# Convolution-branch gates moved into the sample attention stage, and sample sums split by column halves

**Trace summary.** One profiled execution on the slowest core, in us unless ns is written; L12 is line 12 of the kernel. 1 busy time (PEld: TensorE's weight loads), 2 busy tenths in 40 slices (PEclk: granted clock), 3 DMA queues, 4 the chain that ended last, 5 costly groups with the idle time before them and its releaser, 6 DMA issues.

```text
span 1471.5 us, 14856 instructions
## 1 busy us (share of the span) xinstructions
PE 1379.6 (94%) x5843; PEld 868.6 (59%) x5843; DVE 364.4 (25%) x1004; ACT 214.7 (15%) x530; POOL 110.4 (8%) x171
## 2 busy tenths in 40 slices
PE   7999999999899957999999999999999999999963
PEld 4777567777666544677777775445444444444421
DVE  1030003010767825101111112542211111111108
ACT  1001000000578702200000000010100000000001
POOL 1000001020400101000000000003000000000022
PEclk9999999999899958589999999999999999999986
DMA  9963315432210164491120005350199999999532
GB/s 272 102 119 72 124 44 166 94 97 72 83 57 2 54 179 136 143 253 39 81 86 0 0 1 193 125 200 14 51 385 352 331 326 348 332 327 345 185 121 100
DMA packets 121348, 221.17 MB, mean 150 GB/s; under 512 B 19232, under 2 KB 58976, under 8 KB 121125
## 3 DMA queue, kind: packets, MB, share of 16 engines
q1 hardware_dynamic: 106950, 181.79, 36.9%
q0 software_dynamic: 14336, 38.52, 10.1%
HBM read 194.41 MB, written 24.27 MB: 149 GB/s over the span
## 4 chain that ended last, share of the span: by engine, by line
PE 88%; DVE 4%; DMA 3%; SPq 2%; issue 1%; ACT 1%; POOL 0%; POOLq 0%; DVEq 0%; ACTq 0%
PE ps L939 35%; PE ps L1351 15%; PE ps L553 9%; PE ps L1363 7%; PE ps L989 4%; PE ps L1069 3%; PE ps L1104 2%; PE ps L1080 2%; PE ps L1213 2%; PE ps L1026 1%; DMA arena<-cache_nsa_kv_dram 1%; PE ps L1345 1%; PE ps L1174 1%; PE ps L1199 1%; DMA arena<-c_pick_dram 1%
## 5 line engine op out<-in xcount | busy, mean ns | idle before, releaser
L939 PE MATMUL ps<-arena 128*128 128x288 f32 x2080 | 511.2, 409 | 0.6 <-DVE arena L1912 0.6
L939 PEld LDWEIGHTS ps<-arena 128*128 128x128 f32 x2080 | 397.4, 191 | 110.8 <-DVE arena L1912 0.7
L1351 PE MATMUL ps<-arena 128*128 128x512 f32 x512 | 225.0, 592 | 1.9 <-DVE arena L2126 1.9
L1351 PEld LDWEIGHTS ps<-arena 128*128 128x128 f32 x512 | 95.9, 190 | 116.6 <-issue 116.6
L553 PE MATMUL ps<-arena 128*128 128x512 f32 (+3 forms) x456 | 151.1, 543 | 1.9 <-DVE arena L2088 1.7
L553 PEld LDWEIGHTS ps<-arena 128*128 128x128 f32 (+1 forms) x456 | 66.9, 172 | 81.8 <-issue 80.5
L1363 PE MATMUL ps<-arena 128*128 128x512 f32 x256 | 112.6, 593 | 0.9 <-DVE arena L2129 0.9
L1363 PEld LDWEIGHTS ps<-arena 128*128 128x128 f32 x256 | 47.5, 190 | 55.2 <-issue 54.0
L989 PE MATMUL ps<-arena 128*128 128x384 f32 (+1 forms) x192 | 63.9, 494 | 0.0
L1069 PE MATMUL ps<-arena 64*128 64x256 f32 (+4 forms) x288 | 56.2, 450 | 4.4 <-DVE arena L1818 2.7
L1818 DVE CUSTOM_DVE_ANT_0 arena<-ps,arena 128x31 f32<-128x31 f32 (+4 forms) x144 | 52.8, 406 | 10.7 <-PE ps L1080 6.2
(11 more groups left out here) (238 smaller groups left out, 881.1 us busy)
## 6 DMA issues: line engine op xcount, KB each, us to landing
arena<-expert_w_gate_dram SPq DMA_DIRECT2D x16, 2048.0 KB, 9.4
arena<-expert_w_up_dram SPq DMA_DIRECT2D x16, 2048.0 KB, 8.7
arena<-expert_w_down_dram SPq DMA_DIRECT2D x16, 2048.0 KB, 9.8
arena<-w_in_dram SPq DMA_DIRECT2D x12, 1024.0 KB, 11.0
arena<-w_in_dram SPq DMA_DIRECT2D x7, 1536.0 KB, 7.7
y_d<-arena POOLq DMA_DIRECT2D x16, 512.0 KB, 8.3
arena<-w_in_dram SPq DMA_DIRECT2D x3, 2048.0 KB, 14.8
arena<-cache_dil_w_dram SPq DMA_DIRECT2D x22, 256.0 KB, 3.3
```

The source lines that it names most:

```text
L939: mm = nc.tensor.matmul(bank(n, b)[:, 0:HALF], lhs(k), rhs[:, k, b * HALF:(b + 1) * HALF], start=(k == 0), stop=(k == chunks - 1))
L1351: mm = nc.tensor.matmul(ps[:, 2 + j, :], xgT[s][:, k, :], w[:, k, :], start=(k == 0), stop=(k == KC - 1))
```

**Old kernel.**

- median of 3 runs: 1466.64 us (1465.17 to 1468.86)
- the profiled execution: 1473.74 us, span 1471.5 us
- PE, PEld, DVE, ACT busy: 1379.6, 868.6, 364.4, 214.7 us
- mean granted TensorE clock: 0.954
- sample attention with the last pairs' rest: 513.64 to 630.16 us
- branch stage: 630.16 to 895.90 us

**Computes.**

```python
z = x @ w_in                        # all mixers' inputs, and 3 x 1024 merge gates
y_conv = B * conv3(C * h)                       # branch 0, 512 wide
y_dil  = dilated attention, 3 groups x 4 heads   # branch 1, 256 wide
y_nsa  = compressed + selected + window attention # branch 2, 512 wide
g = sigmoid(z[merge_gate])                      # three gates of width 1024
m = g[0] * (y_conv @ w_bc) + g[1] * (y_dil @ w_bd) + g[2] * (y_nsa @ w_bn)
mix = m @ w_out ;  x = LN1(alpha * x + mix)
x = LN2(alpha * x + MoE(x) + sigmoid(x @ ple_gate) * (p @ ple_proj))
```

**Modification.** All of branch 0 (gate and product) leaves `later_tasks()` and is cut into 32 pieces, `early_product(x)`: for chunk `c`, two halves of the gate (8 matmuls of 128x288 each) and then two halves of the product (4 each). ACT takes the gate halves with a sigmoid straight into `mT`, DVE multiplies the product halves onto them; they use PSUM banks 2 and 3, so the sample scores keep two banks in place of four. Pieces 0 and 1 stand among the last pair's steps, the other 30 in a list `SAMPLE_STEPS` that TensorE, ACT, DVE and SP now all follow. The weights of a chunk (512 KB and 256 KB, rows of 512 B) come by `load_early` into two buffers. To make room, the keys have two buffers in place of three, the values four in place of eight, the probabilities two in place of three; all dilated values go by POOL's queue. A fill of turned keys is emptied by DVE and ACT in turn. The keys of sequences 0 and 1 are no longer turned among the last pair's steps. The `snsa` sums take the probabilities as the stationary operand (64 columns) and the 128 value columns as the moving one, the two sequences in the two halves of the array's columns; their result is token-major, and so each has a `turn_sums` too. `load_gates` brings two thirds as much, and the four pieces have buffers of their own.

```diff
+N_EARLY = 4 * KC
...
+def sample_steps():
+    steps = []
+    left = list(range(2, N_EARLY))
...
+    for n in range(4):
+        for b in range(2):
+            with_early(("keys", n, b))
+    with_early(("scores", 0, 0))
+    with_early(("scores", 1, 0))
+    with_early(("turn", 0, 0))
+    with_early(("scores", 2, 0))
+    with_early(("sums", 0, 0), ("keys", 4, 0))
+    with_early(("turn", 1, 0), ("turn_sums", 0, 0), ("keys", 4, 1))
+    with_early(("sums", 1, 0), ("turn", 2, 0), ("keys", 5, 0))
+    with_early(("turn_sums", 1, 0), ("sums", 2, 0), ("keys", 5, 1))
...
+    with_early(("scores", 3, 0))
+    with_early(("scores", 4, 0))
+    with_early(("turn", 3, 0))
+    with_early(("scores", 5, 0))
+    with_early(("sums", 3, 0), ("turn", 4, 0))
+    with_early(("turn_sums", 3, 0), ("sums", 4, 0), ("turn", 5, 0))
+    with_early(("turn_sums", 4, 0), ("sums", 5, 0))
+    with_early(("turn_sums", 5, 0))
+    while left:
+        early()
...
-        for b in range(3):
+        for b in (1, 2):
             t += [("gate", (c, b)), ("branch", (c, b))]
...
+        new_nsa_v = [view(o, 256) for o in (14336, 14592, 48640, 35480)]
+        sum_rows = [view(43000 + 256 * i, 256) for i in range(2)]
...
+        k_cache = [view(o, 1792) for o in (46336, 35832)]
...
+        dil_v_cache = [view(o, 1280) for o in (26616, 27896, 29176, 48896)]
+        nsa_v_cache = [view(o, 512) for o in (48128, 37624, 38136, 40952)]
...
+        early_gate = [view(30712 + 1536 * i, KC, P) for i in range(2)]
+        early_conv = [view(31736 + 1536 * i, 4, P) for i in range(2)]
...
+            def load_early(c):
+                if c >= 2:
+                    sp.wait_ge(early_filled, 4 * (c - 1))
+                sp.dma_start(early_gate[c % 2], A["w_in"][0, :, MERGE0 + P * c:MERGE0 + P * (c + 1)]
+                             .rearrange("(k p) c -> p k c", p=P)).then_inc(early_w_in[c % 2], 16)
+                sp.dma_start(early_conv[c % 2], A["w_branch_conv"][0, :, P * c:P * (c + 1)]
+                             .rearrange("(k p) c -> p k c", p=P)).then_inc(early_w_in[c % 2], 16)
...
             sp.wait_ge(turned, pair_turned(N_PAIRS - 3))
             load_keys(0)
+            sp.wait_ge(turned, pair_turned(N_PAIRS - 2))
             load_keys(1)
...
             sp.wait_ge(keys_kept, 1)
...
+            sp.wait_ge(turned, pair_turned(N_PAIRS - 1))
+            load_keys(2)
+            for n in range(2):
                 load_nsa_values(n)
...
+            load_keys(3)
+            for n in range(2, 4):
                 load_nsa_values(n)
...
+            for kind, a, b in SAMPLE_STEPS:
+                if kind == "early" and a % 4 == 3 and a // 4 + 2 < KC:
+                    load_early(a // 4 + 2)
+                elif kind == "scores" and a in (1, 2):
+                    load_keys(a + 3)
+                elif kind == "keys" and b == 1 and 4 <= a < 6:
+                    load_keys(a + 2)
+                elif kind == "turn_sums" and a in (1, 2):
+                    sp.wait_ge(summed, a + 1)
+                    for n in (2 * a + 2, 2 * a + 3):
+                        load_nsa_values(n)
...
-                            mm = nc.tensor.matmul(dst[:, 64 * n2:64 * n2 + 64], vals,
-                                                  pT_u[0:w, x, 64 * n2:64 * n2 + 64], start=(x == first), stop=(x == final))
+                            mm = nc.tensor.matmul(dst[64 * n2:64 * n2 + 64, 0:P], pT_u[0:w, x, 64 * n2:64 * n2 + 64], vals,
+                                                  start=(x == first), stop=(x == final))
...
+            def early_product(x):
+                c, branch, b = x // 4, x % 4 // 2, x % 2
+                dst = ps[:, 2 + b, 0:HALF]
+                if branch:
+                    pe.wait_ge(early_act, 2 * c + b + 1)
+                    lhs, rhs, chunks = early_conv[c % 2], yconvT, 4
+                else:
+                    pe.wait_ge(early_w_in[c % 2], 32 * (c // 2 + 1))
+                    if c:
+                        pe.wait_ge(early_dve, 2 * c - 1 + b)
+                    lhs, rhs, chunks = early_gate[c % 2], xT, KC
+                for k in range(chunks):
+                    mm = nc.tensor.matmul(dst, lhs[:, k, :], rhs[:, k, b * HALF:(b + 1) * HALF],
+                                          start=(k == 0), stop=(k == chunks - 1))
+                mm.then_inc(early_filled, 1)
...
+            def early_gate_taken(x):
+                c, b = x // 4, x % 2
+                act.wait_ge(early_filled, x + 1)
+                nc.scalar.activation(mT[:, c, b * HALF:(b + 1) * HALF], ps[:, 2 + b, 0:HALF], ACT.Sigmoid).then_inc(early_act, 1)
...
+            def early_gated(x):
+                c, b = x // 4, x % 2
+                dve.wait_ge(early_filled, x + 1)
+                part = mT[:, c, b * HALF:(b + 1) * HALF]
+                v.tensor_tensor(part, part, ps[:, 2 + b, 0:HALF], ALU.mult).then_inc(early_dve, 1)
```

More of the change, by code:

```diff
@@ L226, in turned_pairs, with early, with_early @@
     return pairs + ([step - 1] if N_DIL < step <= N_PAIRS else [])
-def begins_half(u):
-    return u < len(UNITS) and UNITS[u][0] == "sdil"
+N_EARLY = 4 * KC
+def sample_steps():
+    steps = []
+    left = list(range(2, N_EARLY))
+    def early():
+        steps.append(("early", left.pop(0), 0))
+    def with_early(*few):
+        steps.extend(few)
+        early()
[10 more added lines that the diff above has]
+    with_early(("turn_sums", 1, 0), ("sums", 2, 0), ("keys", 5, 1))
+    with_early(("turn_sums", 2, 0), ("keys", 6, 0))
+    with_early(("keys", 6, 1))
+    with_early(("keys", 7, 0))
+    with_early(("keys", 7, 1))
+    with_early(("scores", 3, 0))
[7 more added lines that the diff above has]
+    while left:
+        early()
+    return steps
+SAMPLE_STEPS = sample_steps()
 def fill_plan():
@@ L237, in fill_plan @@
     for step in range(N_PAIRS + 1):
[L238 to L250, removed]
+        fills += [("pair", v, f) for part in range(3) for v in turned_pairs(step) for f in pair_part(v, part)]
+    for kind, a, b in SAMPLE_STEPS:
+        if kind == "keys":
+            fills += [("keys", a, 2 * b), ("keys", a, 2 * b + 1)]
+        elif kind == "turn":
+            fills += [("probs", a, f) for f in range((len(key_tiles(UNITS[a])) + 3) // 4)]
+        elif kind == "turn_sums":
+            fills.append(("sums", a, 0))
     return fills
@@ L1246, in _ @@
             sum_part(N_PAIRS, 2)
-            turn_keys(2)
-            turn_keys(3)
             pe.wait_ge(queries_built, 1)
-            pe.wait_ge(pair_read, 6 * N_PAIRS)
             pe.wait_ge(pair_out, N_PAIRS)
-            for u in range(len(UNITS) + 3):
-                if u < len(UNITS) and not begins_half(u):
-                    scores(u)
-                if 2 <= u < len(UNITS) + 2:
-                    turn(u - 2)
-                if u >= 3:
-                    sums(u - 3)
-                if begins_half(u):
-                    for n in range(4, 8) if u else ():
-                        turn_keys(n)
-                    scores(u)
-                if u >= 4 and UNITS[u - 4][0] == "sdil":
-                    turn_sums(u - 4)
+            for kind, a, b in SAMPLE_STEPS:
+                if kind == "keys":
+                    turn_keys(a, b)
+                elif kind == "scores":
+                    scores(a)
+                elif kind == "turn":
+                    turn(a)
+                elif kind == "sums":
+                    sums(a)
+                elif kind == "turn_sums":
+                    turn_sums(a)
+                else:
+                    early_product(a)
+            pe.wait_ge(early_dve, 2 * KC)
             pe.wait_ge(out_read, len(UNITS))
@@ L1532, in take_part, with take_keys @@
                         take_pair(v, f)
+            def take_keys(n, f):
+                m = fill_at["keys", n, f]
+                act.wait_ge(turned, m + 1)
+                dst = cache_key_rows(n, f)
+                nc.scalar.copy(dst, turn_bank(m)[:, 0:2 * dst.shape[2]].rearrange("p (r c) -> p r c", r=2)).then_inc(act_turned, 1)
             def exponentials(u):
```

290 lines of the change are left out of this document (130 added, 160 removed).

**Forecast.** TensorE was taken as the bound, slowed in the sample stage by key waits and a low clock. Stage 179.1 us (149.7 matmuls, 29.4 waits) plus branch stage 171.9 gave 351.0 against 382.3, hence 1435.3 us; range 1413 to 1456.

**After the run.** Run time went down by 1.7%.

| | before | after |
|---|---|---|
| median | 1466.28 us (1465.17 to 1468.86, 4 runs) | 1443.79 us (1442.72 to 1444.95, 4 runs) |
| the profiled execution | 1473.74 us | 1443.43 us, span 1441.6 us |
| sample stage, with the pieces in the changed kernel | 116.5 us | 177.8 us |
| branch stage | 265.7 us | 171.3 us |
| both together | 382.3 us | 349.1 us |

The ratio of the times is 0.983, 95% interval 0.980 to 0.985: 22.5 us less. The forecast said 31.3 less, 1435.3 us, with a range of 1413 to 1456.

What follows compares the result with a forecast made beforehand.

Steps and rivals of the forecast that it cites:

- The branch stage: Gap-free stage behind the sample stage: 192 of 544 matmuls leave, 93.8 us; 352 stay, 171.9 us.
- The merged stage: Sample attention with the moved pieces and the last pair's rest: 149.7 us of matmuls plus 29.4 of waits, 179.1 us.
- The `snsa` sums: Sample-stage sums in the new operand shape: 1.8 us each, 7.2 for four, up to 17.8 at today's 4.45 each.
- The wait at piece 8: TensorE waits once, about 10 us, for chunk 2's weights, behind 26 us of issuing on SP's queue.
- that for keys 3: TensorE waits 1 us in the merged stage because the keys of sequence 3 also come late.
- the six turnings: TensorE waits for DVE's scaling before each of six `turn` steps of the probabilities: 10.4 us in all.
- What the tables cost: Eight more function-table loads on ACT, 10.3 us, costed at nothing; without cover up to 10 us.
- The clock: Work at the lower level behind the 10 us stand, and shorter falls at the sums: 3 us.
- I take the saving off the median: Final step: 31.3 us, summed against one profiled execution, taken off the median of 1466.6 us, giving 1435.3 us.
- neither covered: Rival: SP's queue is quicker or handovers cost half; 10 to 17 us less, 1422 us; chance 0.18.
- nor larger: Rival: tables on the path, every chunk's weights late, or `snsa` sums no faster; 1446 to 1458 us; chance 0.17.
- stay at the lower clock: Rival: handover gaps keep TensorE at 1.2 GHz through the merged stage; all of it about 1575 us; chance 0.04.

Runs made afterwards that it cites:

- kernel with both edits: Changed kernel with chunk 2's and 3's weights issued earlier on SP's queue and the probability scaling earlier on VectorE: 1411.10 us; repeated on another chip, 1412.66 us.
- the repeated one: Changed kernel with no edit, profiled again on the same chip as the other experiments: 1444.66 us, ratio 0.983 to the kernel before.
- the repeated profile: Kernel before with no edit, profiled again: median 1469.11 us, profiled execution 1468.18 us.
- The sums alone: Kernel before with only the new `snsa` sums by column halves, each followed by its turning, no pieces moved: 1447.52 us; second time 1451.16 us.

**Why the forecast came out as it did.**

**The branch stage**: right. 0.4885 us for each of 352 matmuls gave 171.9 us; it took 171.3, without a gap. In two profiles of the faster kernels TensorE waits 0.5 to 0.6 us there for branch weights, which the prediction had as covered by 2 us.

**The merged stage**: right as a sum, 179.1 us forecast and 177.8 measured, though 181.7 and 181.9 in the two later profiles. The kernel with both edits shows its parts apart: without the long waits the stage takes 149.7 us. That this is the number that the prediction had for its matmuls is chance: PE is busy for 146.9 us of it and the rest are short waits, so the matmuls were put some 3 us too high. With its 3 us for the clock the prediction had 152.7 us of busy time and 26.4 of waits; the first profile has 152.2 and 25.5, the repeated one 155.6 and 26.0.

**The terms.** The `snsa` sums take 2.34 us, not 1.8, and the scores 2.45 and 1.37, not 2.3 and 1.1; the keys went faster, 15.6 us for all eight sequences in the kernel with both edits, not 18.5. The wait at piece 8 was 10.7 us (forecast 10), that for keys 3 was 2.8 to 3.1 (1), the six turnings 9.5 (10.4), one by one 1.22, 1.92, 1.67, 1.22, 1.82, 1.67 against 1.3, 2.0, 1.9, 1.3, 2.0, 1.9. What the tables cost (forecast 0) is at most about 3 us and can't be told from nothing. The clock was the term with the least behind it, 3 us. Against the 146.9 us of the kernel with both edits, PE's busy time is 5.3 us longer in the first profile of the changed kernel and 8.7 in the repeated one, so this term was put at a half to a third. That the stage came out within 1.3 us in the first profile is luck in part: matmuls put too high and a clock put too low cancel.

**The step that made the number too low** is "I take the saving off the median", with the sum made against one profiled execution. That execution was 7.1 us over the median, and the prediction said so, but it didn't ask in which stage. Beside the repeated profile, 3.5 us of it lay in the sample stage, 116.5 us against 113.0 (4.4 lay ahead of the stage, and the part behind was 2.6 shorter), so 382.3 was a long "before" of the two stages: against 378.6, the same forecast of 351.0 gives 27.6 us. The changed kernel's own 352.7 and 353.2 us take off 2 more. With 25.9 us between the stages of the repeated pair, most of the size is accounted for. The result's own 22.5 is lower because its four runs of the kernel before were faster than most: their median is 1466.28 us, and beside the experiments 7 to 19 runs on each of four chips have medians of 1469.4 to 1471.0. Against the kernel before on the same chip the changed one took 25.9 us less (1470.5 and 1444.7) and 25.2 (1470.0 and 1444.8). The interval of the result, 0.980 to 0.985, allows 21 to 29 us.

**What the sum did not see.** It put the new sums at 10.6 us between its two bounds and let the whole of the rest come from filled waits. The experiments give another picture. The sums alone give 19 to 23 us, and the rest of the change 12.6 alone and 3 to 6 beside the sums. The 3 to 6 are a difference of two larger sizes: strewn among the steps the pieces are worth 18.0 us against standing at the end, and the new list with its fewer buffers costs 11 to 15 against the old order. In the kernel before, the waits for keys were 17.7 us (18.5 in the first profile); in the changed one the pieces cover them, and 10.7 + 2.8 + 9.5 = 23.0 us of other waits come. The prediction's sum had the length of the merged stage right without this split, since it compared with a stage whose second half stood at a clock of 0.55. It had that row, 10 us of full work at 0.50 in the earlier trace rows, and wrote that the level doesn't follow from busy time alone, but didn't ask what would happen to that stretch if only the sums changed.

**The rivals.** The waits were neither covered nor larger. The stage did not stay at the lower clock: 0.94, against 0.50 in the rival that the Trainium skill (TensorE: Matmul & The Clock Gate, "HAM oscillation — how this bites in real kernels") was weighed for. Its account, that short bursts between waits for data keep the clock gated, agrees with the trace only behind the waits, for 1 to 6 us of work each time. For the part at 0.55 of the kernel before, with PE busy 98% of the time, waits are no explanation, and no run here shows what in those sums brings the clock down. Nor does the form alone decide it: old sums ran at their full-level 4.45 us three times of four in the kernel with the old sums, and new ones at the lower level, 4.04 us, three times of four with the pieces at the end.

**What to carry to other kernels.**

Before filling holes with work from elsewhere, look at what the stage costs with its own work in the faster form: one changed operand shape gave 19 to 23 us here, and 32 moved pieces with their list and buffers 3 to 6 beside it, until the two kinds of wait that they brought (a weight behind 26 us of issuing, a scaling placed last in VectorE's list) were taken away, which gave 32 to 34 more. When engines follow one list of steps, place a step on the engine that prepares it as early as its inputs allow, not where the waiting engine has it. And set a sum against the stage lengths of two or three profiled executions, not of one.

**What the runs showed of the hardware.**

- An `snsa` sum with 128 stationary and 64 moving columns takes 4.45 us for 28 records at its best and 7.75 at its worst; with 64 stationary and 128 moving columns, two sequences side by side in the array's column halves, it is 2.34 us at the full level and 4.04 at the lower one.
- Full use does not hold the clock: 10.00 of 10.00 us busy at 0.50 in the kernel before, 17.27 of 19.72 us busy at 1.00 once the sums' form was changed. Work behind the old sums can be at the lower level without a wait before it: 1.97 us for eight keys (1.09 at the full level) and 6.10 for a piece of 4.05.
- Waits of 1.2 to 1.9 us between narrow matmuls cost more than their length: six of them, 9.5 us, were worth 13.4 by the medians, from two chips, and 10.4 to 14.5 by the stages (167.4 against 177.8 to 181.9).
- Executions of the kernel before spread over 11 us (1464.6 to 1475.9 in 19 runs beside the first experiments) at mean clocks of 0.948 to 0.956; those of the changed kernel over 1.5 to 5.5 in 4 to 6 runs each. That waits make a kernel less steady is not shown: the one with both edits, without a long wait, spread over 6.3 us in 4 runs.
